# VectorE's dependent operations set apart in a bidirectional S5 and Conformer encoder layer on eight cores

## What was changed

A wait after an operation is replaced by a wait for an older one, where another operation can stand between. Complex products use four scratch areas instead of two and issue four multiplications ahead of the two sums. In a fold or scan step the first product is added to the current values, then the second one. The two halves of each F table are made together, with two scratch areas, and table 0 is no longer split between two places of the list. In E's products the crossed imaginary product goes before the wait. The last loop of the scan works on two runs at a time. The discretisation's two exponential and angle chains are interleaved.

```diff
@@ -197,6 +197,7 @@
             [("t1", [P, 2, GQ, PAIR // 2]), ("t2", [P, 2, GQ, PAIR // 2])],
             [("xb", [P, NT, D]), ("z_ch", [P, CT, TOK])])
         g1, g2 = g12[:, 0:G * H], g12[:, G * H:2 * G * H]
+        g3, g4 = (pt[:].rearrange("p g h j -> p (g h j)")[:, n * G * H:(n + 1) * G * H] for n in range(2))
 
         gg_even, bb, pe, s_sb, z_tok = over(
...
@@ -384,11 +385,12 @@
             pi = qi_t[:, level, :, gs]
             if len(shape) == 4:
                 pr, pi = pr.unsqueeze(3), pi.unsqueeze(3)
-            link_(engine.tensor_tensor(b1, prev, pr.broadcast_to(shape), ALU.mult), False)
-            link_(engine.tensor_tensor(b2, prev[:, ::-1], pi.broadcast_to(shape), ALU.mult))
-            link_(engine.tensor_tensor(b1, b1, b2, ALU.add))
+            first = link_(engine.tensor_tensor(b1, prev, pr.broadcast_to(shape), ALU.mult), False)
+            link_(engine.tensor_tensor(b2, prev[:, ::-1], pi.broadcast_to(shape), ALU.mult), False)
+            engine.wait_ge(s["dve_chain"], first)
+            link_(engine.tensor_tensor(b1, b1, cur, ALU.add))
             for parts, to in o:
-                link_(engine.tensor_tensor(to, cur[parts], b1[parts], ALU.add))
+                link_(engine.tensor_tensor(to, b1[parts], b2[parts], ALU.add))
 
         def fold_unit(engine, link_, unit, b1, b2, levels):
 
...
             engine.tensor_tensor(w_lo[:, i % RING, :], raw[:, n % RAW, :], w_hi[:, i % RING, :].bitcast(F32),
                                  ALU.subtract).then_inc(split_done[i % RING], 1)
 
-        def f_part(engine, link_, q, part, scratch):
+        def f_tables(engine, link_, q):
 
             qg = slice(GQ * q, GQ * q + GQ)
             shape = [P, GQ, H, CH]
             place_, g0 = f_at[q]
             pa = lambda n: pf[:, n, qg, :].unsqueeze(2).broadcast_to(shape)
             co = lambda n: cc[:, n, qg, :].unsqueeze(3).broadcast_to(shape)
-            ri, k = divmod(part, 3)
-            o = place_[:, ri, g0:g0 + GQ, :].rearrange("p g (h j) -> p g h j", j=CH)
-            if k == 0:
-                link_(engine.tensor_tensor(o, pa(0), co((0, 2)[ri]), ALU.mult))
-            elif k == 1:
-                link_(engine.tensor_tensor(scratch, pa(1), co((1, 0)[ri]), ALU.mult))
-            else:
-                link_(engine.tensor_tensor(o, o, scratch, ALU.subtract))
+            re, im = (place_[:, ri, g0:g0 + GQ, :].rearrange("p g (h j) -> p g h j", j=CH) for ri in range(2))
+            beside = t1[:].rearrange("p a g n -> p (a g n)").rearrange("p (g h j) -> p g h j", g=GQ, h=H)
+            link_(engine.tensor_tensor(re, pa(0), co(0), ALU.mult), False)
+            crossed_re = link_(engine.tensor_tensor(pt[:], pa(1), co(1), ALU.mult), False)
+            link_(engine.tensor_tensor(im, pa(0), co(2), ALU.mult), False)
+            crossed_im = link_(engine.tensor_tensor(beside, pa(1), co(0), ALU.mult), False)
+            engine.wait_ge(s["dve_chain"], crossed_re)
+            link_(engine.tensor_tensor(re, re, pt[:], ALU.subtract), False)
+            engine.wait_ge(s["dve_chain"], crossed_im)
+            link_(engine.tensor_tensor(im, im, beside, ALU.subtract))
 
...
+
+                return link(v.tensor_tensor(o, a, b, op), False)
 
             def tt(o, a, b, op):
...
                 sizes = dict(zip("ab", shape[1:]))
-                p1 = g1[:, 0:n].rearrange(pat, **sizes)
-                p2 = g2[:, 0:n].rearrange(pat, **sizes)
-                tt(p1, ar, br, ALU.mult)
-                tt(p2, ai, bi, ALU.mult)
-                tt(out_re, p1, p2, ALU.subtract)
-                tt(p1, ar, bi, ALU.mult)
-                tt(p2, ai, br, ALU.mult)
-                tt(out_im, p1, p2, ALU.add)
+                p1, p2, p3, p4 = (a[:, 0:n].rearrange(pat, **sizes) for a in (g1, g2, g3, g4))
+                tt_ahead(p1, ar, br, ALU.mult)
+                real = tt_ahead(p2, ai, bi, ALU.mult)
+                tt_ahead(p3, ar, bi, ALU.mult)
+                imaginary = tt_ahead(p4, ai, br, ALU.mult)
+                v.wait_ge(s["dve_chain"], real)
+                tt_ahead(out_re, p1, p2, ALU.subtract)
+                v.wait_ge(s["dve_chain"], imaginary)
+                tt(out_im, p3, p4, ALU.add)
 
             def low_x(n):
 
...
-                expm1(em, pow2, xr)
-                ts(kk_, th, 1.0 / (2 * math.pi), MAGIC, ALU.mult, ALU.add)
-                ts(kk_, kk_, MAGIC, None, ALU.subtract)
-                for part in (6.28125, 0.0019350051879882812, 3.019915981956752e-07):
-                    stt(th, kk_, -part, th, ALU.mult, ALU.add)
+                n = tss(xr, xr, 88.0, -87.0, ALU.min, ALU.max)
+                m = tss(kk_, th, 1.0 / (2 * math.pi), MAGIC, ALU.mult, ALU.add)
+                v.wait_ge(s["dve_chain"], n)
+                n = tss(kr, xr, 1.0 / math.log(2.0), MAGIC, ALU.mult, ALU.add)
+                v.wait_ge(s["dve_chain"], m)
+                m = tss(kk_, kk_, MAGIC, None, ALU.subtract)
+                v.wait_ge(s["dve_chain"], n)
...
+                v.wait_ge(s["dve_chain"], m)
                 link(v.tensor_scalar(pv[:, HALF], pv[:, HALF], 1.5707964, -1.5707964, ALU.min, ALU.max))
                 v.sem_inc(s["angle_ready"], 1)
 
+                m = tss(pvi[:], kr, 127.0, None, ALU.add)
+                n = link(v.scalar_tensor_tensor(out=pol, in0=pol, scalar=1.0 / 120, in1=r, op0=ALU.add, op1=ALU.mult), False)
+                v.wait_ge(s["dve_chain"], m)
+                m = tss(pvi[:], pvi[:], 23, None, ALU.logical_shift_left)
+                v.wait_ge(s["dve_chain"], n)
...
+                stt(em, pow2, -1.0, pol, ALU.add, ALU.add)
...
-                stt(c1, hs, -2.0, hs, ALU.mult, ALU.mult)
-                stt(sn, hs, 2.0, pv[:, HCOS], ALU.mult, ALU.mult)
-                tt(ar1, em, c1, ALU.mult)
-                tt(ar1, ar1, em, ALU.add)
-                tt(ar1, ar1, c1, ALU.add)
-                stt(ai, em, 1.0, sn, ALU.add, ALU.mult)
-                ts(ar, ar1, 1.0, None, ALU.add)
+                t2_ = pv[:, 18]
+                cosine = link(v.scalar_tensor_tensor(out=c1, in0=hs, scalar=-2.0, in1=hs, op0=ALU.mult, op1=ALU.mult), False)
+                sine = link(v.scalar_tensor_tensor(out=sn, in0=hs, scalar=2.0, in1=pv[:, HCOS], op0=ALU.mult,
+                                                   op1=ALU.mult), False)
+                tt_ahead(den, lr, lr, ALU.mult)
+                squares = tt_ahead(t1_, li, li, ALU.mult)
+                v.wait_ge(s["dve_chain"], cosine)
+                product = tt_ahead(ar1, em, c1, ALU.mult)
+                v.wait_ge(s["dve_chain"], sine)
+                link(v.scalar_tensor_tensor(out=ai, in0=em, scalar=1.0, in1=sn, op0=ALU.add, op1=ALU.mult), False)
+                v.wait_ge(s["dve_chain"], product)
+                product = tt_ahead(ar1, ar1, em, ALU.add)
+                v.wait_ge(s["dve_chain"], squares)
+                squares = tt_ahead(den, den, t1_, ALU.add)
+                v.wait_ge(s["dve_chain"], product)
+                tt_ahead(ar1, ar1, c1, ALU.add)
                 low_w(0)
-                tt(den, lr, lr, ALU.mult)
-                tt(t1_, li, li, ALU.mult)
-                tt(den, den, t1_, ALU.add)
-                link(v.reciprocal(den, den))
+                v.wait_ge(s["dve_chain"], made[0])
+                link(v.reciprocal(den, den), False)
+                tt_ahead(qr, ar1, lr, ALU.mult)
+                real = tt_ahead(t1_, ai, li, ALU.mult)
+                tt_ahead(qi, ai, lr, ALU.mult)
+                imaginary = tt_ahead(t2_, ar1, li, ALU.mult)
+                v.wait_ge(s["dve_chain"], real)
+                real = tt_ahead(qr, qr, t1_, ALU.add)
+                v.wait_ge(s["dve_chain"], imaginary)
+                imaginary = tt_ahead(qi, qi, t2_, ALU.subtract)
+                v.wait_ge(s["dve_chain"], real)
+                tt_ahead(qr, qr, den, ALU.mult)
+                v.wait_ge(s["dve_chain"], imaginary)
+                tt_ahead(qi, qi, den, ALU.mult)
+                link(v.tensor_scalar(ar, ar1, 1.0, None, ALU.add), False)
                 low_w(1)
-                tt(qr, ar1, lr, ALU.mult)
-                tt(t1_, ai, li, ALU.mult)
-                tt(qr, qr, t1_, ALU.add)
-                tt(qr, qr, den, ALU.mult)
-                tt(qi, ai, lr, ALU.mult)
-                tt(t1_, ar1, li, ALU.mult)
-                tt(qi, qi, t1_, ALU.subtract)
-                tt(qi, qi, den, ALU.mult)
+                v.wait_ge(s["dve_chain"], made[0])
                 over_h = lambda a: a.unsqueeze(2).broadcast_to([P, G, H])
                 low_x(KD)
                 cmul(bb[:, 0], bb[:, 1], over_h(qr), over_h(qi), b_in[:, 0], b_in[:, 1], [P, G, H])
...
-                link(gg_product(v, q, gg(q)[:, 0], 0, 0))
-                link(gg_product(v, q, p2, 1, 1))
-                link(v.tensor_tensor(gg(q)[:, 0], gg(q)[:, 0], p2, ALU.subtract))
-                v.sem_inc(s["gg_made"], 1)
+                link(gg_product(v, q, gg(q)[:, 0], 0, 0), False)
```

(121 more changed lines are left out.)

## What the kernel has to compute

```python
h = rms_norm(x, mix_norm_pre)
proj = h @ w_in                        # 1024 -> [conv value 512 | conv gate 512 | S5 input 512]
c = conv_val * sigmoid(conv_gate)
c = silu(layer_norm(depthwise_conv(c, conv_dw_w, conv_dw_b), conv_ln_g, conv_ln_b))   # 31 taps

def s5_direction(u, ..., reverse):     # forward and backward, 32 groups of 16 channels, 64 states
    a_bar = exp(lam * dt)              # complex
    b_bar = ((a_bar - 1.0) / lam)[:, :, None] * (b_re + 1j * b_im)
    bu = einsum("blgh,gph->blgp", u, b_bar)
    states = associative_scan(x_t = a_bar * x_(t-1) + bu_t, reverse=reverse)
    return real(einsum("blgp,ghp->blgh", states, c_mat))

y = y_fwd + y_bwd + d_skip * u
z = gelu(y); s = z * sigmoid(z @ glu_w + glu_b)
x = x + rms_norm(concat([c, s]) @ w_out, mix_norm_post)
h = rms_norm(x, ffn_norm_pre)
f = (silu(h @ ffn_w_gate) * (h @ ffn_w_up)) @ ffn_w_down
x = x + rms_norm(f, ffn_norm_post)
```

## Baseline

| | |
|---|---|
| time, median of 3 runs | 578.8 us (578.54 to 583.19) |
| span of the profiled execution | 591.2 us on the slowest core; the cores lie between 574.6 and 591.2 us |
| TensorE busy | 531.1 us (90%) |
| VectorE busy | 299.3 us (51%), 650 instructions |
| ScalarE busy | 297.1 us (50%) |
| chain that ended last | TensorE 60%, VectorE 30%, DMA 4%, ScalarE 3% |

### Profiler output for the unedited kernel

The page is one execution under the profiler, slowest core; times in us unless marked ns, Lnnn a source line. Parts: engine busy times, 40 slices in busy tenths (PEclk is TensorE's granted clock), DMA queues, the critical chain, the costliest instruction groups (busy, mean ns, idle before and its releaser), DMA issues.

```text
span 591.2 us, 7746 instructions; the slowest of 8 cores (574.6 to 591.2 us)
## 1 busy us (share of the span) xinstructions
PE 531.1 (90%) x2952; PEld 442.0 (75%) x2952; DVE 299.3 (51%) x650; ACT 297.1 (50%) x520; POOL 165.7 (28%) x82
## 2 busy tenths in 40 slices
PE   6996988997889988879639999699999999999996
PEld 4445767876767867758539864499999999988884
DVE  4189949899989599999962010331112121200003
ACT  3464546784663399997323721453334343453332
POOL 1300000000000000000000000357787878798881
PEclk8888989998998978989959989798889998889899
DMA  8666645815536423110031032625555554556531
GB/s 219 203 233 209 210 146 186 249 40 177 109 128 194 142 73 72 37 36 1 1 105 39 1 118 96 213 72 178 179 177 180 162 184 156 191 183 195 178 107 71
DMA packets 48309, 80.53 MB, mean 136 GB/s; under 512 B 23872, under 2 KB 29184, under 8 KB 48144
## 3 DMA queue, kind: packets, MB, share of 16 engines
q1 hardware_dynamic: 45680, 70.33, 38.3%
q10 hardware_dynamic: 2592, 9.70, 5.1%
HBM read 74.22 MB, written 5.80 MB: 135 GB/s over the span
## 4 chain that ended last, share of the span: by engine, by line
PE 60%; DVE 30%; DMA 4%; ACT 3%; issue 2%; SPq 0%; DVEq 0%; ACTq 0%
PE ps L1212 38%; PE ps L1430 5%; PE ps L1362 4%; DVE t L387 3%; DVE t L389 3%; DVE t L388 3%; PE ps L1455 3%; DVE s_sb L391 3%; DMA raw<-in_w_units 2%; PE ps L1269 1%; DVE pt L432 1%; DMA raw<-in_x_units 1%; PE ps L1453 1%; DVE x_lo L797 1%; PE ps L1325 1%
## 5 line engine op out<-in xcount | busy, mean ns | idle before, releaser
L417 POOL TENSOR_TENSOR w_lo<-raw,w_hi 128x1024 fp32r<-128x1024 f32 x66 | 158.0, 2408 | 397.7 <-ACT w_hi L477 397.6
L1212 PE MATMUL ps<-t_hi,w_hi 128*128 128x256 f32 x352 | 102.9, 292 | 0.0
L1212 PE MATMUL ps<-t_lo,w_hi 128*128 128x256 f32 x352 | 102.9, 292 | 0.0
L1212 PE MATMUL ps<-t_hi,w_lo 128*128 128x256 f32 x352 | 102.8, 292 | 0.0
L477 ACT ACTIVATE w_hi<-raw 128x1024 fp32r<-128x1024 f32 x66 | 67.3, 1055 | 37.1 <-PE ps L1212 31.5
L1212 PEld LDWEIGHTS ps<-t_hi,w_hi 128*128 128x128 f32 x352 | 71.7, 204 | 0.1
L1212 PEld LDWEIGHTS ps<-t_lo,w_hi 128*128 128x128 f32 x352 | 71.6, 203 | 0.0
L1212 PEld LDWEIGHTS ps<-t_hi,w_lo 128*128 128x128 f32 x352 | 71.3, 203 | 0.0
L1382 PE MATMUL ps<-cin,diag 128*128 128x256 f32 x248 | 59.3, 401 | 4.7 <-ACT diag L645 4.4
L1193 DVE TENSOR_TENSOR act_t<-act_t,ps 128x256 f32<-128x256 f32 x22 | 9.3, 422 | 105.4 <-ACT act_t L747 105.4
L1382 PEld LDWEIGHTS ps<-cin,diag 128*128 128x128 f32 x248 | 49.6, 203 | 13.2 <-ACT diag L645 5.1
(11 more groups left out here) (208 smaller groups left out, 915.8 us busy)
## 6 DMA issues: line engine op xcount, KB each, us to landing
raw<-in_w_units SPq DMA_DIRECT2D x87, 512.0 KB, 3.4
rows<-in_x_rows ACTq DMA_DIRECT2D x16, 512.0 KB, 5.1
raw<-in_x_units SPq DMA_DIRECT2D x15, 512.0 KB, 5.1
u_scratch<-u_st SPq DMA_DIRECT2D x16, 256.0 KB, 3.2
u_sb<-u_scratch SPq DMA_DIRECT2D x16, 256.0 KB, 4.4
m_in<-t_scratch SPq DMA_DIRECT2D x32, 64.0 KB, 2.3
x_cols<-in_x_columns ACTq DMA_DIRECT2D x1, 1152.0 KB, 9.3
xb<-in_x_own SPq DMA_DIRECT2D x2, 512.0 KB, 4.1
```

Source lines behind the costliest of these rows:

```text
L417: engine.tensor_tensor(w_lo[:, i % RING, :], raw[:, n % RAW, :], w_hi[:, i % RING, :].bitcast(F32), ALU.subtract).then_inc(split_done[i % ...
L1212: last = pe_.matmul(o, l, r, start=start and n == 0, stop=stop and n == 2)
```

## Measured

Change in run time: -0.75%.

Measured side by side, the changed kernel took 575.75 us against 578.62 us (medians). The ratio is 0.9925, with a 95% interval of 0.9905 to 0.9944: a gain of 0.75%, about 4.3 us, where 8.8 us had been forecast (570 against 578.8 us). On the forecast's footing the changed kernel takes 0.9925 x 578.8 = 574.5 us.

The account below looks back on a forecast made before the run. The prediction took VectorE's dependent chains, for which TensorE waits, to bound the kernel: 578.8 - 5.7 (late) - 4.0 (early) = 569.1 us, put at 570 for a possibly lower TensorE clock; range 564.5 to 575.5.

Parts of the forecast that it names:

- Step 1: In one fold level on VectorE: an operation's wait for the one just before it costs about 0.11 us.
- Step 2: From the fifth fold to the end of the scan: 57 removed VectorE waits at 0.1 us save 5.7 us.
- Step 3: VectorE's earlier chain, from 30 us on: removed waits count to 6 us, of which 4 us reach the end.
- the strongest way to a slower kernel: Whole first F table before x's last low part starves TensorE, density costs clock: 581 us; slower by over 1% 0.03.
- Step 4: Somewhere on TensorE: running denser, it may be granted a lower clock, so 570 us instead of 569.1.

## Afterwards

### Why the forecast was half right

The forecast added up two savings, 5.7 us late and 4 us early, and measured were 4.3 us in all. The main cause: the late saving came out whole, and the early one was made and lost again, because two groups of VectorE's operations moved in the same change to places where TensorE waits for what stands behind them, the low parts of x (VectorE makes the low parts of x and w, and TensorE multiplies with them). With both groups back in their old places the kernel took 0.974 of the time before, 15 us less, and not 0.9925.

**Step 1, a wait of an operation for its neighbour costs 0.11 us: right.** In one fold level the first sum started 0.72 us after the product before it, and starts 0.60 us after it where it no longer waits for that product.

**Step 2, the late stretch, 5.7 us: right.** 57 waits were counted from the fifth fold of the chunk states to the end of the scan, at 0.1 us each, on the ground that TensorE stood 15.4 us for the scanned states. The stretch took 102.7 us before and takes 97.0 us with the change, on all eight cores. With these edits alone (fold and scan step, the scan's closing loop, F tables 1 to 3) the kernel took 0.992 of the time before, all that the whole change reached (0.9925, 4.3 us), and without them it took 1.002. So the measured gain comes from these edits. TensorE's wait for the scanned states is still 8.8 us or more.

**Step 3, the front, 4 us of 6: wrong, and this is the step that failed.** The forecast took 4 of 6 us that the count of waits gave for VectorE's work ahead of the late stretch, as what would reach the end. The saving itself was there: VectorE scaled the first block of u 5.2 us earlier (26.9 against 32.1 us behind its first low part of w). But with the front's edits alone the kernel took 1.002 of the time before (0.9994 to 1.0045), and a step on the way to the late stretch, normalising the columns of the core's own tokens, came no earlier. Two moves in the same change had given the lead away.

1. *Half of F table 0 left its gap.* F table 0 is the first of the output-side tables, and its real half is three operations of VectorE (3.8 us). Before, VectorE's work ahead of the first fold, this half among it, ended just when ScalarE had the chunk states ready for it (124.86 and 124.88 us); the half was free. The forecast counted the waits removed in the front and did not ask what VectorE would be waiting for behind them. With the change VectorE stands 10.6 us ahead of the first fold, and the half runs ahead of the last low part of x, for which TensorE stands 4.6 us instead of 1.4. This move alone, made on the kernel before, cost 1.0% (5.6 us), and undone in the changed kernel it gave 0.983 instead of 0.9925. The forecast had named this place as the strongest way to a slower kernel, and left it out of the sum.
2. *The products for E, the input-side tables, were regrouped.* Four products and a difference (5.7 us) stood between two low parts of x, where it had been three operations (3.9 us). TensorE then waited 2.7 and 3.5 us near 66 and 84 us; with the old order it waited 0.3 and 1.4 us, and the first fold started 4.9 us earlier. By its time alone this run (0.989) is not set apart from the whole change; with half of F table 0 put back as well the ratio was 0.974, against 0.983 with the half alone.

The small result thus doesn't mean that waits are worth little: the two moves took back 10.6 of 15 us. These 15 us are more than the 11.7 us that the forecast's full count comes to (5.7 and 6). In the traces 6.1 us of them are there by the first fold and 1.3 us more by the last low part of x, 5.8 us come from the fifth fold on, and the rest isn't traced.

**Step 4, a denser TensorE may be granted a lower clock, 0.9 us: no run shows it.** What the traces show is a clock that fell behind TensorE's waits. After a 4.59 us wait its matmuls started 0.43 us apart, the rate of the 1.2 GHz level, and 0.24 us later on. With half of F table 0 back in its gap that wait was 1.3 us, the clock stayed up, and a wait of VectorE that hangs on TensorE was 3.0 us shorter. From 60 to 90 us TensorE was denser with the old order of E's products, at a clock of 1.00 and not 0.89. The Trainium skill, page "TensorE: Matmul & The Clock Gate", section "HAM oscillation — how this bites in real kernels", describes the same mechanism for gaps in which TensorE waits for a DMA, and these rows agree with it for waits on VectorE. A dense stretch can have a lower clock too, but these rows don't tie it to the change: from 400 to 560 us TensorE is busy throughout in both profiled executions, at 0.90 on core 1 before and at 1.00 on core 0 after.

The time lies inside the range of 564.5 to 575.5 us, at its slow end (0.9925 x 578.8 = 574.5 us; the median of all runs, 575.75 us, lies just outside). That it does is no credit to step 3, which was off by its whole size. Most of the chance (0.78) was put on a gain of over 1%, and it was 0.75%.

### What to carry to other kernels

When independent operations are put between dependent ones, check two things that a count of removed waits doesn't show: whether the operation moved had been filling time in which its engine would stand anyway, and whether another engine waits for what now comes behind it. An in-order engine's list is a schedule for its consumers; so it is safest to fill a wait only with work that already stood between the same two deliveries. The longest new wait in the trace (here VectorE's 10.6 us) shows where a lead is being thrown away.

### What the runs showed of the hardware

- On VectorE even an operation of 32 elements in each partition pays the wait for its neighbour: in the doubled powers the starts are 0.22 to 0.23 us apart before, and 0.10 to 0.12 us apart where the change issues four products ahead. For 1024 elements the same wait shows as 1.26 against 1.14 us. Over the whole late stretch 57 such waits came to 5.8 us, 0.10 us each.
- A wait of 1.4 us left TensorE's clock as it was; waits of 4.6 and 5.2 us were followed by matmuls at the lower level. In between both were seen: on core 5 a wait of 2.4 us after the change was followed by a granted clock of 0.67 from 140 to 145 us, and one of 2.8 us before it by 1.00 in the same window. The cost of a starved TensorE can be more than the wait: where its last wait for x was 4.6 us and not 1.3 us, VectorE waited 5.5 us and not 2.6 us for a result that hangs on TensorE's next products.
- In each pair of cores (0 and 1, 2 and 3, and so on) one starts its first low part of w later: after the change at 30.1 and 24.7 us on cores 0 and 1, 31.1 and 24.4 us on 2 and 3. The later core of a pair also ended later by 2 to 7 us, and the slowest core is the kernel's time. In the trace after the change the later one of cores 0 and 1 waits longer for a transfer of w: on core 0 ScalarE stands 6.1 us for it and scales the last part ahead of its sines at 25.2 us, on core 1 at 19.9 us. Why that transfer lands later on one core of a pair was not tried.
